# Delta rule's transposes, statistics and first group's matrices made between the units of the short convolution's projection; decays spread by a selector

## The diff under test

The head of the delta rule is cut into six pieces that TensorE issues after chosen units of the short convolution's projection (`after_unit`), into the four banks that the projection doesn't use; the first group's products of keys go to banks 0 and 1. ScalarE's and VectorE's parts of the head are put between their splits of the weight units. The cumulative sums are no longer made again for each head by a product of a broadcast column with a mask: they are made once for all 16 rows (`rowsT`, in an upper and a lower part, eight copies over the partitions), and each head's row is spread by a one-pass product with a broadcast column of a constant selector (`pick`), which holds for all four groups. Several tiles move to another area (`mwork`), and the clearing of two tiles by GpSimd comes after the projection.

```diff
+    ("pick", 16),
...
+        mwork = place("mwork", [P, 4 * XA_H * S], offset=mem_at)
+        pick = place("pick", [P, 16], F32R)
+        rowsT = place("rowsT", [P, 3, S], F32R, offset=work_at + 4 * 18432)
...
-                Gemm(pe, "ev_sc").column_chunk(c)
-
-            pe.wait_ge(s_silu, 6)
-            wait_chunks_taken(pe, after("ev_sc"))
...
-            for d in range(2):
-                for piece in PIECES[d]:
-                    pe_delta_pre(pe, 0, d, piece)
+                Gemm(pe, "ev_sc").column_chunk(c, after_unit=lambda u, c=c: pe_delta_head(pe, c, u))
...
+        def pe_delta_head(pe, c, u):
+
+            if (c, u) == (0, 1):
+                pe.wait_ge(s_silu, 6)
+                pe.wait_ge(s_abv, 2)
+                pe_delta_turn(pe, dn_vT)
+            elif (c, u) == (1, 2):
+                pe_delta_turn(pe, dn_kT, taken=True)
+            elif (c, u) == (2, 2):
+                pe.wait_ge(s_g, 1)
+                pe.wait_ge(s_kv_a, 6)
...
+                for d in range(2):
+                    for t in range(NT):
+                        m = nc.tensor.matmul(aux[2][:, (2 * d + t) * P:(2 * d + t + 1) * P], lhsT=eightfold(decay_rows, t),
+                                             rhs=const_of("causal", 2 * d + 1), start=True, stop=True)
...
+            elif (c, u) == (4, 0):
+                pe.wait_ge(s_stats, 1)
+                pe.wait_ge(s_kv_a, 8)
...
+            elif (c, u) == (4, 3):
+                pe.wait_ge(s_head_act, 1)
+                for d in range(2):
+                    for piece in ("cum", "beta"):
+                        pe_delta_pre(pe, 0, d, piece)
+            elif (c, u) == (5, 0):
+                wait_chunks_taken(pe, starts["ev_sc"][0] + 5)
+                for piece in ("kk", "kq"):
+                    pe_delta_pre(pe, 0, 0, piece)
...
             for i in range(2):
+                h = 2 * hp + i
+                if piece in ("cum", "beta"):
+                    own = pick[:, 8 * d + h:8 * d + h + 1].broadcast_to([P, P])
+                    m = nc.tensor.matmul(out[:, i * S:(i + 1) * S], lhsT=own, rhs=rowsT[:, d if piece == "cum" else 2, :],
+                                         start=True, stop=True)
+                    continue
                 for t in range(NT):
...
-                    if piece == "cum":
-                        lhsT = decay_g[:, t, 8 * d + h:8 * d + h + 1].broadcast_to([P, P])
-                        rhs = const_of("causal", 2 * d + 1)
-                    elif piece == "beta":
-                        lhsT, rhs = brk[:, t, 8 * d + h:8 * d + h + 1].broadcast_to([P, P]), ident
...
+            lo_sc(4, 8)
+            for d in range(2):
+                dve_delta_DB(dve, 0, d)
+            take_gated(4)
+            for d in range(2):
+                lo_sc(5, 1 + d)
+                dve_delta_QKT(dve, 0, d)
+            for d in range(2):
+                lo_sc(5, 3 + d)
+                dve_delta_AT(dve, 0, d)
             for d in range(2):
                 dve_inv_first(dve, 0, dn_inv[0], d)
+            take_output(5)
...
         def pool_even(pool):
-            pool.wait_ge(s_stats, 1)
+            pool_delta_masks(pool, 0)
+            wait_chunks_taken(pool, after("ev_sc"))
             for Tf in dn_Tt:
                 m = pool_clear(Tf)
             m.then_inc(iv_clear, 1)
-            pool_delta_masks(pool, 0)
```

More of the change, by code:

```diff
@@ L214, in R, with M @@
             return view(rwork, at, *shape)
+        def M(at, *shape):
+            return view(mwork, at, *shape)
         def four(ap):
@@ L255, in build @@
         s_dsq, s_kvt, s_kv_a, s_kv_d = sem("s_dsq"), sem("s_kvt"), sem("s_kv_a"), sem("s_kv_d")
-        s_dss, s_cum, s_cumv, s_dms, s_dsd, s_dE, s_stats = (
-            sem(n) for n in ("s_dss", "s_cum", "s_cumv", "s_dms", "s_dsd", "s_dE", "s_stats"))
+        s_head_pe, s_head_act, s_head_dve, s_stats = (sem(n) for n in ("s_head_pe", "s_head_act", "s_head_dve", "s_stats"))
         s_prb = sem("s_prb")
@@ L1215, in build @@
         dn_vT = W(6144, DN_H, S)
-        q_sq, k_sq = H(0, DN_H, S), H(2048, NT, DN_H, P)
-        dn_AT = [R(2048, 2, 4, P), W(G, 2, 4, P)]
+        sc_conv = W(G + 2048, 4, S)
+        q_sq, k_sq = M(2048, DN_H, S), M(0, NT, DN_H, P)
+        dn_AT = [M(3072, 2, 4, P), W(G, 2, 4, P)]
         dn_Tt = [R(1024, 2, 4, P), W(G + 2048, 2, 4, P)]
-        QKT = [R(0, 2, 4, P), H(0, 2, 4, P)]
-        Dm, DB = R(3072, 2, 4, P), R(4096, 2, 4, P)
+        QKT = [M(2048, 2, 4, P), H(0, 2, 4, P)]
+        Dm, DB = M(0, 2, 4, P), M(1024, 2, 4, P)
         qTg = [H(1024, 2, 2, P), H(1536, 2, 2, P)]
-        eg, vb1, vb2, kd1, vn1, vn2, S1 = (H(2048 + 512 * i, 2, 2, P) for i in range(7))
+        eg = W(G + 3584, 2, 2, P)
+        vb1, vb2, kd1, vn1, vn2, S1 = (H(2560 + 512 * i, 2, 2, P) for i in range(6))
         dn_inv = [(V(at, 2, 4, HALF), V(at + 512, 2, 4, HALF), W(G + 3072, 2, 4, HALF),
@@ L1243, in build @@
         N_SC = 6
+        decay_rows, brk_rows = W(17664, NT, 8, 16), W(17920, NT, 8, 16)
         def conv_w(name, tile, tap):
@@ L1247, in conv_w, with eightfold, rows_of, act_rows_hi @@
             return par[:, i:i + 1]
+        def eightfold(v, t):
+            return v[:, t].rearrange("p r n -> p (r n)")
+        def rows_of(group):
+            return (rowsT[:, 0:2, :], aux[2][:, :]) if group == 0 else (rowsT[:, 2, :], aux[3][:, 0:S])
+        def act_rows_hi(act, group):
+            dst, src = rows_of(group)
+            act.wait_ge(s_head_pe, 4 if group else 2)
+            nc.scalar.activation(dst if group else dst.rearrange("p d s -> p (d s)"), src, ACT.Copy).then_inc(s_head_act, 1)
+        def dve_rows_lo(dve, group):
+            dst, src = rows_of(group)
+            dst = dst if group else dst.rearrange("p d s -> p (d s)")
+            dve.wait_ge(s_head_act, 5 if group else 3)
+            nc.vector.tensor_tensor(dst[32:64], src[32:64], f32(dst[32:64]), SUB).then_inc(s_head_dve, 1)
         def per_dir(v, t, d, hp):
@@ L1349, in pre_banks @@
             cum_bank = 4 if hp == 0 and d == 1 else 6
-            return {"cum": bank[cum_bank], "beta": bank[cum_bank + 1], "kk": bank[2], "kq": bank[3]}
+            pair = 2 if hp else 0
+            return {"cum": bank[cum_bank], "beta": bank[cum_bank + 1], "kk": bank[pair], "kq": bank[pair + 1]}
+        def pe_delta_head(pe, c, u):
[9 more added lines that the diff above has]
+                for t in range(NT):
+                    for kind, masks_ in enumerate(((1, 3), (2, 0))):
+                        for d in range(2):
+                            at = t * 32 + kind * 16 + 8 * d
+                            m = nc.tensor.matmul(aux[1][:, at:at + 8], lhsT=const_of("causal", masks_[d]),
+                                                 rhs=decay_g[:, t, 8 * d:8 * d + 8], start=True, stop=True)
+                m.then_inc(s_head_pe, 1)
+                pe.wait_ge(s_kv_a, 7)
+                for d in range(2):
+                    for t in range(NT):
+                        m = nc.tensor.matmul(aux[2][:, (2 * d + t) * P:(2 * d + t + 1) * P], lhsT=eightfold(decay_rows, t),
+                                             rhs=const_of("causal", 2 * d + 1), start=True, stop=True)
+                m.then_inc(s_head_pe, 1)
+                pe.wait_ge(s_dsq, 1)
+                for t in range(NT):
+                    for h in range(DN_H):
+                        m = nc.tensor.matmul(aux[0][:, 8 * t + h:8 * t + h + 1], lhsT=q_sq[:, h, t * P:(t + 1) * P],
+                                             rhs=ones_col, start=True, stop=True)
+                m.then_inc(s_head_pe, 1)
+            elif (c, u) == (4, 0):
+                pe.wait_ge(s_stats, 1)
+                pe.wait_ge(s_kv_a, 8)
+                for t in range(NT):
+                    m = nc.tensor.matmul(aux[3][:, t * P:(t + 1) * P], lhsT=eightfold(brk_rows, t), rhs=ident, start=True, stop=True)
+                m.then_inc(s_head_pe, 1)
+            elif (c, u) == (4, 3):
[7 more added lines that the diff above has]
+                    pe_delta_pre(pe, 0, 0, piece)
@@ L1352, in pe_delta_pre, with pe_delta_turn @@
+        def pe_delta_turn(pe, src, taken=False):
+            for b in range(4):
+                if taken:
+                    pe.wait_ge(s_kv_a, b + 1)
+                for t in range(NT):
+                    for i in range(2):
+                        m = nc.tensor.transpose(aux[b][:, (2 * t + i) * P:(2 * t + i + 1) * P],
+                                                src[:, 2 * b + i, t * P:(t + 1) * P], ident)
+                m.then_inc(s_kvt, 1)
         def pe_delta_pre(pe, hp, d, piece):
@@ L1358, in pe_delta_pre @@
                 pe.wait_ge(s_AT, 2 * hp + d)
+            if hp == 1 and piece == "kk":
+                wait_chunks_taken(pe, after("ev_sc"))
+            if piece in ("cum", "beta"):
+                pe.wait_ge(s_head_dve, 2 if piece == "cum" else 4)
             for i in range(2):
+                h = 2 * hp + i
```

(89 more changed lines are left out.)

45 lines of the change are left out of this document (15 added, 30 removed).

## What the kernel has to compute

```python
def even_mixer(h, w_in, w_out, conv_qkv, a_log, dt_bias, out_gain, conv_sc):
    p = h @ w_in
    qkv = jax.nn.silu(centred_dwconv(p[..., :c1], conv_qkv)).astype(f32)
    q, k, v = [t.reshape(B, S, DN_HEADS, DN_HEAD_DIM) for t in jnp.split(qkv, 3, axis=-1)]
    q = l2_normalize(q) * (DN_HEAD_DIM ** -0.5)
    k = l2_normalize(k)
    ...
    g = -jnp.exp(a_log.astype(f32)) * jax.nn.softplus(ab[:, :, 2:4] + dt_bias.astype(f32))
    o_fwd = gated_delta_rule(q, k, v, g[:, :, 0], beta[:, :, 0])
    o_bwd = flip(gated_delta_rule(flip(q), flip(k), flip(v), flip(g[:, :, 1]), flip(beta[:, :, 1])))
    ...
    b_gate, c_gate, u_in = jnp.split(p[..., c3:], 3, axis=-1)
    y_sc = b_gate * centred_dwconv(c_gate * u_in, conv_sc)
    return jnp.concatenate([y_dn, y_sc.astype(h.dtype)], axis=-1) @ w_out

def gated_delta_rule(q, k, v, g, beta):
    ...
    gc = jnp.cumsum(to_chunks(g), axis=-1)
    diff = gc[..., :, None] - gc[..., None, :]
    decay = jnp.where(lower, jnp.exp(jnp.where(lower, diff, 0.0)), 0.0)
    a_mat = jnp.where(strict, jnp.einsum('bnhid,bnhjd->bnhij', kb, kc) * decay, 0.0)
    unit_lower = a_mat + jnp.eye(C, dtype=a_mat.dtype)
    u = solve(unit_lower, vb)
    w = solve(unit_lower, kb * jnp.exp(gc)[..., None])
    qk = jnp.where(lower, jnp.einsum('bnhid,bnhjd->bnhij', qc, kc) * decay, 0.0)
    ...
```

## Baseline

| | before |
|---|---|
| time, median of 3 | 2865.39 us |
| profiled execution | 2865.1 us |
| its span | 2863.3 us |
| PE busy (share of the span) | 2766.4 us (97%) |
| DVE busy | 1555.8 us (54%) |
| ACT busy | 1303.0 us (46%) |
| POOL busy | 119.6 us (4%) |
| PE's share of the chain that ended last | 91% |

### Profiler output for the unedited kernel

The page is one execution under the profiler, slowest core; times in us unless marked ns, Lnnn a source line. Parts: engine busy times, 40 slices in busy tenths (PEclk is TensorE's granted clock), DMA queues, the critical chain, the costliest instruction groups (busy, mean ns, idle before and its releaser), DMA issues.

```text
span 2863.3 us, 44423 instructions
## 1 busy us (share of the span) xinstructions
PE 2766.4 (97%) x18050; PEld 2430.6 (85%) x18050; DVE 1555.8 (54%) x2080; ACT 1303.0 (46%) x1726; POOL 119.6 (4%) x167
## 2 busy tenths in 40 slices
PE   8999989999999999999999998799999999999999
PEld 8999978778888888888899898688888888888887
DVE  5555455575555555555544556654654555555554
ACT  4543333464553544435444444333654445354453
POOL 0000033000000000000000000250000000000000
PEclk9999987899999999999999999897999999999999
DMA  7455400444455555555544554002534555555554
GB/s 277 164 189 189 165 2 2 156 173 143 170 191 195 188 196 179 202 193 180 195 141 173 194 191 159 1 2 75 183 144 173 190 180 200 197 187 193 185 187 146
DMA packets 67801, 461.71 MB, mean 161 GB/s; under 512 B 7023, under 2 KB 10223, under 8 KB 13084
## 3 DMA queue, kind: packets, MB, share of 16 engines
q1 hardware_dynamic: 63824, 449.46, 43.8%
q10 hardware_dynamic: 3500, 5.21, 0.5%
q0 software_dynamic: 288, 4.19, 0.4%
HBM read 456.72 MB, written 5.27 MB: 161 GB/s over the span
## 4 chain that ended last, share of the span: by engine, by line
PE 91%; DVE 5%; ACT 2%; issue 1%; DMA 0%; ACTq 0%; POOL 0%; DVEq 0%; POOLq 0%
PE bank L405 17%; PE bank L386 13%; PE bank L388 13%; PE bank L387 13%; PE bank L407 9%; PE bank L428 5%; PE bank L430 5%; PE bank L429 5%; PE bank L1108 1%; PE bank L1135 1%; PE bank L1370 1%; DVE split_lo L337 1%; PE bank L2227 1%; ACT split_hi L330 0%; DVE hT L578 0%
## 5 line engine op out<-in xcount | busy, mean ns | idle before, releaser
L337 DVE TENSOR_TENSOR split_lo<-raw,split_hi 128x1024 fp32r<-128x1024 f32 x840 | 1019.7, 1224 | 964.2 <-ACT split_hi L330 963.9
L330 ACT ACTIVATE split_hi<-raw 128x1024 fp32r<-128x1024 f32 x840 | 881.1, 1058 | 1168.6 <-PE bank L388 576.3
L405 PE MATMUL bank<-hT,split_hi 128*128 128x512 f32 x2048 | 716.1, 394 | 1.5 <-DVE hT L578 1.5
L407 PE MATMUL bank<-hT,split_lo 128*128 128x256 f32 x2048 | 573.7, 280 | 0.7 <-issue 0.7
L405 PEld LDWEIGHTS bank<-hT,split_hi 128*128 128x128 f32 x2048 | 383.8, 187 | 92.1 <-issue 2.3
L386 PE MATMUL bank<-split_hi,u_hi 128*128 128x512 f32 x1152 | 449.4, 390 | 0.0
L388 PE MATMUL bank<-split_hi,u_lo 128*128 128x512 f32 x1152 | 448.4, 389 | 0.0
L387 PE MATMUL bank<-split_lo,u_hi 128*128 128x512 f32 x1152 | 448.3, 389 | 0.0
L407 PEld LDWEIGHTS bank<-hT,split_lo 128*128 128x128 f32 x2048 | 386.6, 189 | 1.8 <-issue 1.7
L428 PE MATMUL bank<-hT,split_hi 128*128 128x256 f32 x1328 | 377.8, 284 | 3.1 <-DVE hT L578 1.8
L430 PE MATMUL bank<-hT,split_lo 128*128 128x256 f32 x1328 | 377.2, 284 | 0.0
(11 more groups left out here) (446 smaller groups left out, 2336.3 us busy)
## 6 DMA issues: line engine op xcount, KB each, us to landing
raw<-in_stream SPq DMA_DIRECT2D x420, 1024.0 KB, 4.8
work<-in_mem POOLq DMA_DIRECT2D x2, 2048.0 KB, 8.4
bias_rows<-bias_line SPq DMA_DIRECT2D x1, 3072.0 KB, 14.2
hwork<-bias_rows ACTq DMA_DIRECT2D x2, 1536.0 KB, 9.8
x<-in_x SPq DMA_DIRECT2D x1, 2048.0 KB, 9.2
out<-x SPq DMA_DIRECT2D x4, 512.0 KB, 5.0
rwork<-in_wide ACTq DMA_DIRECT2D x1, 1280.0 KB, 13.9
const<-in_masks SPq DMA_DIRECT2D x1, 1121.5 KB, 13.5
```

Of the source, the lines that this page charges most:

```text
L330: nc.scalar.activation(split_hi[:, u % SPLIT], raw[:, b % RAW, (u % 2) * UNIT:(u % 2 + 1) * UNIT], ACT.Copy).then_inc(s_hi, 1)
L337: nc.vector.tensor_tensor(split_lo[:, u % SPLIT], raw[:, b % RAW, (u % 2) * UNIT:(u % 2 + 1) * UNIT], f32(split_hi[:, u % SPLIT]), SUB).th ...
L405: nc.tensor.matmul(out[:, :], lhsT=w_hi[:, cols], rhs=hT[:, k].rearrange("p two s -> p (two s)"), start=k == 0, stop=False)
L407: m = nc.tensor.matmul(out[:, S:2 * S], lhsT=w_lo[:, cols], rhs=hT_hi[:, k, :], start=False, stop=k == KD - 1)
```

## Expected

TensorE was taken to bound the projection up to 355 us, then the head's chain through all engines. Net 28.0 - 0.5 - 14 - 1.5 = 12, plus 5 and 1, gives 18 us: 2847 us, 8 in 10 between 2837 and 2856 us.

## Timing with the edit

Run time stayed within half a per cent, down by 0.31%.

The changed kernel takes 2861.6 us, the median of 20 runs (2857.31 to 2867.06), the kernel before 2867.61 us in 20 runs beside it (2863.84 to 2880.89). The ratio, 0.9969 with a 95% interval of 0.996 to 0.9979, is reckoned from all of these runs: some 9 us faster, half of what was forecast (the medians lie 6.0 us apart, the means 8.7 us). The profiled execution took 2862.63 us, its span is 2860.8 us.

The account below looks back on a forecast made before the run.

Parts of the forecast that it names:

- The head goes away, but for 0.5 us.: Between the last projection product and the first inverse product: almost all of 28.0 us goes, 0.5 us left for the first inverse step.
- TensorE's part of the head adds 14 us to the projection.: In the projection: 16.2 us of TensorE work, less 3.4 us for shorter pieces, plus 1.6 us for rows; some 14 us.
- Stalls in the projection of 1 to 2 us, where a unit's split comes late.: In the projection: 1 to 2 us of stalls where a unit's split comes late, counted as 1.5 us.
- The groups get 5 us shorter by the selector, and 1 us by a better clock.: In the groups: twelve pieces shrink, about 11 us of TensorE work, counted as 5 us; the inverse's longer-kept clock gives 1 us.
- Nothing changes outside the even mixer.: Later stages: the forecast has no term for them; its 18 us come from head, projection and groups alone.
- The forecast's strongest way to the other side: Projection: late splits at six insertions, 25 us of stalls, lower clock, no gain in groups; about 2880 us; slower 0.05.

## Review

### Why the prediction was half right

The kernel got some 9 us faster, not 18. The main cause of the gain is that the chain of 28 to 29 us between the projection and the first inverse is gone from the path. The main cause of its size is what was paid for that: the projection takes 153.7 us in place of 133.7 us. With 28.5 us removed, 20.0 us added and 4.4 us saved in the groups, the even mixer is 13.0 us shorter in the first two traces of each kernel. Of the 5 us that are missing there against the forecast, the stalls in the projection alone make 5.6; the other terms nearly cancel. And in the same traces 6 to 10 us go in the odd layer, which the change doesn't touch.

- *The head goes away, but for 0.5 us.* Right: the first inverse product starts within 0.1 us of the projection's last product. What the forecast didn't have is that GpSimd's clearing of two tiles, now behind the projection, comes ahead of its part of the inverse; TensorE waits 1.15 us for that part.
- *TensorE's part of the head adds 14 us to the projection.* Right in kind and nearly in size: with the pieces spread so that nothing stalls it was 12.9 us, at a granted clock of 1.00; the 16.2 us that the forecast set out from had been measured at 0.88 and 0.75.
- *Stalls in the projection of 1 to 2 us, where a unit's split comes late.* This is the first step that failed. They cost 7.1 us, and none of it was a late split: TensorE waited 2.2 us for a bank that VectorE had yet to empty, and the granted clock was at 0.50 (1.2 GHz) for 6.8 us, from within the 16 one-column products of the statistics on, and for 3.4 us behind the wait. When the statistics were cut into four pieces behind four units, and the products of keys put one unit later, the clock stayed at 1.00, and the projection took 146.6 us (the kernel 0.996 of the time before, 0.9946 to 0.9975, which doesn't stand out from the 0.9969 of the changed one). The forecast priced small products at their duration alone; the clock that they leave to what follows is part of their price.
- *The groups get 5 us shorter by the selector, and 1 us by a better clock.* Nearly right for the first: 4.4 us in all by the mean of two traces each, 3.3 us by all the traces that hold the two kernels' even mixers unchanged (five at 116.6 to 119.0 us, three at 113.3 to 115.8 us). With the selector alone, TensorE idle ahead of the inverse as before, the groups took 113.3 us, as in the changed kernel; with the head moved alone they took 119.2 us. So the saving is the selector's, and the 1 us for the clock did not show.
- *Nothing changes outside the even mixer.* The forecast took this for granted, and in the traces it is the second step that failed. The odd layer from its key projection to its output projection took 434.0 and 437.9 us in place of 428.2 and 428.1, with TensorE's granted clock at 0.88 in place of 0.91 over the part behind its input projections (first trace of each). The reason is open. The changed program has fewer instructions, and a 16 KB load of code falls into the time in which ScalarE issues a transfer; the issue takes 5.8 to 5.9 us in place of 4.9 to 5.0 us, and TensorE waits that much longer. Some 100 added instructions ahead of the odd layer brought both the load and the loss into the kernel before (issue 5.76 us, 437.2 us), and some 160 took both out of the changed kernel (4.52 us, 427.3 us). But with the selector alone the load fell into the issue as well (5.38 us), and the stretch stayed at 428.4 us. And the changed kernel with the 160 instructions, without a load in the issue, was still 3.3 us behind the kernel before at the state product of the scan's second group; it caught up only later, at a clock of 1.00 where the kernel before had 0.90. So the stretch changes with the code's place, but the load in the issue is not shown to be the cause.

What stays open is also how much the odd layer costs on average. The two profiled executions of the changed kernel (2862.63 and 2863.12 us) are 2.7 us shorter than the two of the kernel before (2865.1 and 2866.07 us), while the means of 20 runs each lie 8.7 us apart (6 to 11.5 us by the interval). The kernel before ranges from 2863.84 to 2880.89 us, both its profiled executions lie near the lower end, and no longer one was profiled; so these traces may put a larger loss on the change than it has in the mean. With the code shifted the changed kernel was not measurably better (0.9966), and the needless products of the shift cost about 3 us themselves.

The forecast's strongest way to the other side, 25 us of stalls through late splits at all six insertions, did not come about: TensorE waited only at one of them, and not for a split. Its clock did halve in the projection, for 10.2 us in all, but not through late splits.

### What to carry to other kernels

Work moved from an idle stretch under a bound engine costs its duration there, and on TensorE also what it does to the clock: here 6.8 us of small products in one go, the last 16 of them of one column, brought 6.8 us at half speed, and the same products in four short pieces between large ones brought none, so look at PEclk just behind each piece. Two parts of a change can each show no gain and gain together, as the selector did here, whose preparation cost in the open what it saved. When a stage that wasn't touched changes length, compare the two traces from one common instruction on, look for the first one that differs, and look at the instruction queue, whose loads move when the number of instructions changes (158 packets before, 154 after). Then follow the difference through the stage before naming a cause: two stretches of equal length can be slow in different places.

### What was not expected of the hardware

- Where a packet of instructions fell into ScalarE's issue of a 1280 KB transfer, the issue took about 1 us more (5.4 to 5.9 us in five traces with it, 4.5 to 5.0 us in six without). The Trainium skill's page "DMA: Bandwidth & Descriptors" (SWDGE vs HWDGE vs iDMA) says that each DMA engine goes round-robin between its internal queues; that a packet of the instruction queue (q8) lands amid those of the transfer (q10) agrees with that, while how the engines chose between them no run here shows.
- In a stage of short dependent steps the length goes with the granted clock, for the same work: 213.4 us at 0.91, 212.5 us at 0.90, 219.2 us at 0.88, 222.4 us at 0.85. What decides where its low stretches fall is not shown.
- In the feed-forward stages, eight units of a wide chunk take 22.19 or 22.62 us, and which of the two changes between turns and between executions of one kernel, at PEclk 1.00.
